# Attention sums as rounded hi and lo products, the fourth projection moved behind the last output, and the first state-space convolution issued one group early

## The diff under test

In the attention, `soft` is split into a hi copy (ScalarE) and a lo remainder (VectorE) in the rounded format, and the sums take two rounded products in place of one full-precision one. The triangle and the ones are copied once to the rounded format. The fourth projection of a group moves behind the last output, and the weight tile is released with the second head's scores of the next group. In the state-space branch `conv(i + 1, 0)` is issued in group i, ahead of the last post step.

```diff
--- before.py
+++ after.py
@@ -907,8 +907,11 @@
         qk = sb("qk", [P, 4, T])
         a = sb("a", [P, 2, Z_COLS])
         soft = sb("soft", [P, 2, Z_COLS])
+        entry.square = soft[:, 1, 0:T]
+        soft_hi, soft_lo = (sb(f"soft_{n}", [P, 2, Z_COLS], F32R) for n in ("hi", "lo"))
+        tri, ones = (sb(n, [P, P], F32R) for n in ("tri", "ones"))
+        soft_hi_done = sem(c, "sb_soft_hi_done")
         wt = sb("wt", [P, 2, Z_COLS])
-        entry.square = sb("square", [P, T])[:, :]
         (v_taken, v_grouped, projected, qk_taken, z_done, ln_steps, soft_done, soft_masked,
          sums_done, wt_done, wt_masked, pv_done, o_taken) = (sem(c, f"sb_{n}") for n in (
              "v_taken", "v_grouped", "projected", "qk_taken", "z_done", "ln_steps",
@@ -951,6 +954,11 @@
                 act.wait_ge(ln_steps, n * 3 + 2)
                 nc.scalar.activation(a[:, p], a[:, p], ACT.Ln, bias=1.0).then_inc(ln_steps, 1)
 
+            def soft_high(n, p):
+
+                act.wait_ge(soft_masked, n * 5 + 4)
+                nc.scalar.copy(soft_hi[:, p], soft[:, p]).then_inc(soft_hi_done, 1)
+
             def weights(n, p, credit=1):
 
                 act.wait_ge(sums_done, n + 2)
@@ -967,6 +975,7 @@
             for j in range(2):
                 split_hi(c, act, uq, j)
             exp_ln(0, 0)
+            soft_high(0, 0)
 
             def body(i, more):
                 for hh in range(4):
@@ -976,8 +985,11 @@
                         for j in range(2):
                             split_hi(c, act, uq + i + 1, j)
                     weights(i * 4 + hh, hh % 2, credit=2 if hh == 0 else 1)
-                    if more and hh == 3:
+                    if hh < 3:
+                        soft_high(i * 4 + hh + 1, (hh + 1) % 2)
+                    elif more:
                         exp_ln(i * 4 + 4, 0)
+                        soft_high(i * 4 + 4, 0)
 
             with act.Fori(0, last) as i:
                 body(i, True)
@@ -1002,6 +1014,14 @@
 
             dve.sem_inc(soft_done, 1)
 
+            def soft_low(n, p):
+
+                dve.wait_ge(soft_hi_done, n + 1)
+                nc.vector.tensor_tensor(soft_lo[:, p], soft[:, p], soft_hi[:, p].bitcast(F32), ALU.subtract
+                                        ).then_inc(soft_masked, 1)
+
+            nc.vector.tensor_copy(tri[:, :], c.neg_tri[:, :])
+            nc.vector.tensor_copy(ones[:, :], c.neg_ones[:, :])
             def take_v(m, j):
                 dve.wait_ge(c.tile_used, 2 * (u0 + m) + j + 3)
                 nc.vector.tensor_tensor(v[:, :, (2 * m + j) * 256:(2 * m + j + 1) * 256],
@@ -1033,6 +1053,7 @@
             nc.vector.scalar_tensor_tensor(soft[:, 0], z[0][:, 0:Z_COLS], 0.0, a[:, 0], ALU.max,
                                            ALU.add).then_inc(soft_done, 1)
             causal(soft[:, 0], soft_done, soft_masked, 0, 1)
+            soft_low(0, 0)
 
             def take_o(i, half):
 
@@ -1043,8 +1064,7 @@
             def body(i, more):
                 for hh in range(4):
                     if more and hh:
-                        for m in ((0,), (1,), (2, 3))[hh - 1]:
-                            take(m, i + 1)
+                        take(hh - 1, i + 1)
                     if more and hh == 0:
                         for j in range(2):
                             split_lo(c, dve, uq + i + 1, j)
@@ -1053,10 +1073,15 @@
                     if hh == 3:
                         take_o(i, 0)
                     causal(wt[:, hh % 2], wt_done, wt_masked, i * 4 + hh)
-                    if hh == 3:
+                    if hh < 3:
+                        soft_low(i * 4 + hh + 1, (hh + 1) % 2)
+                    else:
                         if more:
                             softplus(i * 4 + 4, 0)
+                            soft_low(i * 4 + 4, 0)
                         take_o(i, 1)
+                        if more:
+                            take(3, i + 1)
 
             with dve.Fori(0, last) as i:
                 body(i, True)
@@ -1111,17 +1136,19 @@
 
             def sums(n, hh, frees=0):
                 p = hh % 2
-                pe.wait_ge(soft_masked, n * 4 + 4)
+                pe.wait_ge(soft_masked, n * 5 + 5)
                 for j in (0, 1, 3, 2):
-                    mm = nc.tensor.matmul(z[p][:, z_cols(j)], c.neg_tri[:, :], soft[:, p, z_cols(j)], start=False,
-                                          stop=False, skip_group_check=True)
+                    for part in (soft_hi, soft_lo):
+                        mm = nc.tensor.matmul(z[p][:, z_cols(j)], tri[:, :], part[:, p, z_cols(j)], start=False,
+                                              stop=False, skip_group_check=True)
                     if j < frees:
                         mm.then_inc(c.tile_used, 1)
                 for j in (0, 1, 2):
                     for later in range(j + 1, TC):
-                        mm = nc.tensor.matmul(z[p][:, z_cols(j, (later - j) * P)], c.neg_ones[:, :],
-                                              soft[:, p, z_cols(later)], start=False, stop=True,
-                                              skip_group_check=True)
+                        for part in (soft_hi, soft_lo):
+                            mm = nc.tensor.matmul(z[p][:, z_cols(j, (later - j) * P)], ones[:, :],
+                                                  part[:, p, z_cols(later)], start=False, stop=True,
+                                                  skip_group_check=True)
                 mm.then_inc(sums_done, 1)
 
             def outputs(i, hh):
@@ -1150,10 +1177,12 @@
 
             def body(i, more, first=False):
                 n = i * 4
-                scores(n + 1, 1, first)
+                scores(n + 1, 1, first, frees=0 if first else 2)
                 sums(n, 0)
                 if more:
                     project_chunk(i + 1, 0)
+                if not first:
+                    pe.wait_ge(qk_taken, i * 4 + 4)
                 scores(n + 2, 2)
                 sums(n + 1, 1)
                 outputs(i, 0)
@@ -1164,13 +1193,14 @@
                 outputs(i, 1)
                 if more:
                     project_chunk(i + 1, 2)
-                    project_chunk(i + 1, 3)
-                sums(n + 3, 3, frees=2 if more else 0)
+                sums(n + 3, 3)
                 outputs(i, 2)
                 if more:
-                    pe.wait_ge(qk_taken, i * 4 + 8)
+                    pe.wait_ge(qk_taken, i * 4 + 6)
                     scores(n + 4, 0)
                 outputs(i, 3)
+                if more:
+                    project_chunk(i + 1, 3)
 
             body(0, True, first=True)
             with pe.Fori(1, last) as i:
@@ -1914,7 +1944,7 @@
                                     c.vec[:, bass.ds(i * 2 + j + vec_at("ssd_norm"), 1)], None, ALU.mult).then_inc(y_taken, 1)
 
             def body(i, more, more2):
-                for m in range(4):
+                for m in range(1, 4):
                     conv(i, m)
                     if m == 1 and not (isinstance(i, int) and i == 0):
                         take_y(i - 1)
@@ -1931,6 +1961,9 @@
                     split_lo(c, dve, UB(i + 1), 1, KD * P)
                 pre(i, 3)
                 post(i, 2)
+                if more:
+                    dve.wait_ge(turned, i * 5 + 5)
+                    conv(i + 1, 0)
                 if more2:
                     split_lo(c, dve, UA(i + 2), 0)
                 post(i, 3)
@@ -1986,6 +2019,7 @@
             for u, j, cols in ((UB(0), 1, KD * P), (UA(1), 0, TILE), (UA(1), 1, TILE)):
                 split_lo(c, dve, u, j, cols)
             dve.wait_ge(conv_loaded, 32)
+            conv(0, 0)
             body(0, True, True)
             with dve.Fori(1, last - 1) as i:
                 body(i, True, True)
```

## The computation

```python
def stick_breaking_attention(h, w_in, w_out):      # 512 tokens, 16 heads of 64
    q, k, v = jnp.split(h @ w_in, 3, axis=-1)
    ...
    for blk in range(s // BLOCK):
        z = jnp.einsum('bhtd,bhsd->bhts', qb, kb).astype(jnp.float32) * scale
        log_beta = jax.nn.log_sigmoid(z)
        log_keep = jnp.where(causal, log_beta - z, 0.0)
        later = lax.cumsum(log_keep, axis=3, reverse=True) - log_keep
        weights = jnp.where(causal, jnp.exp(log_beta + later), 0.0)
        outs.append(jnp.einsum('bhts,bhsd->bhtd', weights.astype(vb.dtype), vb))
    ...
def ssd_branch(z, xs, bs, cs, dt, ...):            # 8 groups, 512 channels each (x, b, c)
    xbc = jnp.concatenate([xs, bs, cs], axis=-1)
    xbc = jax.nn.silu(causal_dwconv(xbc, conv_w) + conv_b) * valid
    ...
    y = ssd_chunked_scan(...)
    y = group_rmsnorm(y * jax.nn.silu(z.astype(jnp.float32)), norm_g, SSD_N_GROUPS)
```

## Baseline

| what | value |
|---|---|
| time, median of 3 runs | 4839.27 us (4835.81 to 4861.7) |
| the profiled execution | 4862.61 us, span 4860.8 us |
| PE busy | 4531.6 us, 93% |
| DVE, ACT, POOL busy | 2486.3, 1427.5, 358.0 us (51%, 29%, 7%) |
| attention groups, 473 to 695 us: PE busy | 51.22 of 52, 50.61 of 55, 57.19 of 60, 51.93 of 55 us |
| state-space groups, 64 us each: PE busy, DVE busy | 54.97 and 43.67 us in 2457 to 2521 us |
| mean granted clock of PE | 0.961; 0.92 to 0.95 in three state-space groups |
| mean of ACT's hi copy and of DVE's lo subtraction | 1735 and 2096 ns, most at 128x2048 |
| start to start of 512-column rounded products | 0.23 us |

### Profiler output for the unedited kernel

The page is one execution under the profiler, slowest core; times in us unless marked ns, Lnnn a source line. Parts: engine busy times, 40 slices in busy tenths (PEclk is TensorE's granted clock), DMA queues, the critical chain, the costliest instruction groups (busy, mean ns, idle before and its releaser), DMA issues. The chain is left out here.

```text
span 4860.8 us, 59077 instructions
## 1 busy us (share of the span) xinstructions
PE 4531.6 (93%) x22231; PEld 3782.2 (78%) x22231; DVE 2486.3 (51%) x3529; ACT 1427.5 (29%) x1515; POOL 358.0 (7%) x213
## 2 busy tenths in 40 slices
PE   8999999999997899988887798899999999999997
PEld 7887668888886678877776687677778888888886
DVE  4333334334334543336667333358888885455554
ACT  3222333222221432223333222233333333222222
POOL 0000000000000000001112000000000000333331
PEclk9999999999998699999998899999999999999998
DMA  3332012232231023221111232245555656655653
GB/s 113 101 89 87 26 35 95 92 94 99 92 98 52 0 78 103 86 73 53 52 52 35 65 91 87 72 145 131 137 130 152 194 173 203 212 190 193 196 194 109
DMA packets 502095, 519.82 MB, mean 107 GB/s; under 512 B 24664, under 2 KB 463060, under 8 KB 500964
## 3 DMA queue, kind: packets, MB, share of 16 engines
q1 hardware_dynamic: 501988, 518.41, 34.3%
HBM read 444.94 MB, written 73.40 MB: 107 GB/s over the span
## 5 line engine op out<-in xcount | busy, mean ns | idle before, releaser
L78 DVE TENSOR_TENSOR w_lo<-w_raw,w_hi 128x2048 fp32r<-128x2048 f32 (+2 forms) x322 | 674.4, 2096 | 973.3 <-ACT w_hi L72 973.3
L72 ACT CAST w_hi<-w_raw 128x2048 fp32r<-128x2048 f32 (+2 forms) x322 | 557.8, 1735 | 1319.8 <-PE psum L3027 491.1
L94 PE MATMUL psum<-h_hi,w_hi 128*128 128x512 f32 x1472 | 576.1, 391 | 7.2 <-DVE sb_qk L1017 4.8
L95 PE MATMUL psum<-h_lo,w_hi 128*128 128x512 f32 x1472 | 572.9, 389 | 0.0
L96 PE MATMUL psum<-h_hi,w_lo 128*128 128x512 f32 x1472 | 572.8, 389 | 0.0
L94 PE MATMUL psum<-h_hi_peer,w_hi 128*128 128x512 f32 x1104 | 437.7, 396 | 24.0 <-DVE w_lo L2874 17.4
L96 PE MATMUL psum<-h_hi_peer,w_lo 128*128 128x512 f32 x1104 | 431.2, 391 | 0.0
L95 PE MATMUL psum<-h_lo_peer,w_hi 128*128 128x512 f32 x1104 | 430.8, 390 | 0.0
L3025 PE MATMUL psum<-pr_act_hi,w_hi 128*128 128x512 f32 x1024 | 398.3, 389 | 0.0
L3026 PE MATMUL psum<-pr_act_lo,w_hi 128*128 128x512 f32 x1024 | 398.3, 389 | 0.0
L3027 PE MATMUL psum<-pr_act_hi,w_lo 128*128 128x512 f32 x1024 | 398.3, 389 | 0.0
(11 more groups left out here) (451 smaller groups left out, 7755.2 us busy)
## 6 DMA issues: line engine op xcount, KB each, us to landing
w_raw<-in_ffn_w_gate_up_dram SPq DMA_DIRECT2D x176, 512.0 KB, 4.1
w_raw<-in_peer_u_dram SPq DMA_DIRECT2D x256, 256.0 KB, 4.6
w_raw<-in_peer_v_dram SPq DMA_DIRECT2D x128, 512.0 KB, 4.3
w_raw<-in_w_in_dram SPq DMA_DIRECT2D x64, 512.0 KB, 4.2
peer_hidden<-pr_q SPq DMA_DIRECT2D x64, 512.0 KB, 4.1
peer_gates<-pr_staged SPq DMA_DIRECT2D x8, 4096.0 KB, 12.9
pr_back<-peer_hidden SPq DMA_DIRECT2D x64, 512.0 KB, 6.1
pr_gate<-peer_gates SPq DMA_DIRECT2D x64, 512.0 KB, 7.1
```

The source lines that it names most:

```text
L72: c.nc.scalar.copy(c.hi[:, slot, :cols], c.raw[:, slot, :cols]).then_inc(c.hi_ready, 1)
L78: c.nc.vector.tensor_tensor(c.lo[:, slot, :cols], c.raw[:, slot, :cols], c.hi[:, slot, :cols].bitcast(F32), ALU.subtract).then_inc(c.lo_re ...
L94: c.nc.tensor.matmul(out, w_hi, x_hi, start=(n == 0), stop=False)
L95: c.nc.tensor.matmul(out, w_hi, x_lo, start=False, stop=False)
```

## On the chip

The edit hardly moved the run time (-0.41%).

| | kernel before | changed kernel |
|---|---|---|
| median of 20 runs | 4839.6 us | 4829.88 us |
| lowest, highest | 4835.59, 4865.59 us | 4804.88, 4836.11 us |
| ratio, 95% interval | | 0.9959 (0.9945 to 0.9973) |
| profiled execution | 4862.61 us | 4831.77 us |
| mean granted clock of it | 0.961 | 0.960 |

The change is worth 0.4%, about 10 us, where 43 us were forecast. The times of each kernel lie on two levels. Of the 20 executions of the kernel before, 11 took 4835.6 to 4839.7 us and 9 took 4861.4 to 4865.6 us. Of the changed kernel's, one took 4804.88 us and 19 took 4827.6 to 4836.1 us. Both profiled executions are of the upper level.

What follows compares the result with a forecast made beforehand. TensorE was taken to bound the attention groups. Attention at 19 us and the state-space groups at 24 us sum to 43 us off, giving 4796 us, range 4776 to 4820.

Steps and rivals of the forecast that it cites:

- Every stage that the edits do not touch keeps its length, so 43 us come off the median: Whole kernel: only attention and state-space groups were given gains, 43 us together, for 4796 us; other stages were given no change.
- a slightly lower granted clock: Whole kernel: named as a likelier shortfall, beside half of one gain lost; no size or chance of its own.
- Sums at 2.8 us a head in place of 4.4: Attention, TensorE: 20 rounded products replace full-precision sums, saving 1.6 us a head, 26 us over 16 heads.
- Hi copy and lo remainder at 1.1 and 1.4 us: Attention, between mask and sums: per head ScalarE copies 1280 more columns and VectorE subtracts 1280, about 1.1 and 1.4 us.
- One wait of about 5.4 us at a group's start in place of two of 1.7 to 1.9: Attention group start, TensorE: waits of 1.74 and 1.87 us become one; groups with projections gain 4.7 us, three of them 14.
- The last group, forecast at 5 us gained: Attention's last group: no projection hides the longer chain, yet it was forecast to gain about 5 us.
- The first head: Attention's first head: given no term of its own, counted among the 16 heads saving 26 us.
- The fourth projection behind the last output covers the longer chain: Attention groups: the moved projection covers the added ScalarE copy and VectorE subtraction, about 1.1 and 1.4 us a head.
- The convolution a group early gives 24 us: State-space groups: TensorE's 3.96 us wait for the raw buffer goes; seven groups at about 3.4 us, 24 us.

## Afterwards

### Why the prediction was wrong

The measured gain is 10 us of 4840 (ratio 0.9959, 0.9945 to 0.9973), and 43 were forecast. The main cause is a stage that the change does not touch. Sliding-window attention takes either 152.5 to 153.4 or 178.6 to 181.5 us in the traces, by TensorE's granted clock (0.77 to 0.78 or 0.65 to 0.67 over the stage, with VectorE and ScalarE equally busy). Both traces with the short form are of executions on the lower level (4814.81 and 4804.71 us), and none of the eight with the long form is. By their times 11 of 20 executions of the kernel before had the short form, and only 1 of 20 of the changed kernel. At the same form the change is worth about 32 us; the shift to the long form gives some 22 of them back at the median. Without that shift the median would have been near 4808 us (4840 less 32, an estimate), inside the stated range.

**Every stage that the edits do not touch keeps its length, so 43 us come off the median: the step that failed first.** The sum took 43 us off a median of 4839 us, while its rows came from an execution of 4862.61 us. Those 23 us stood in the table of the kernel before and were put at nothing; a slightly lower granted clock was named as a likely shortfall, without a stage or a price. Of the earlier kernel's executions about half took some 26 us more than the others, and that is the length of one form of the sliding-window attention less the other. That what runs ahead of the stage sets how often each form is met was shown by adding TensorE products ahead of it and changing nothing else. With about 1 us added, none of 10 executions of the changed kernel were on the lower level; with about 2 us, 6 of 10; with about 3 us, 5 of 6, and the median fell from 4829.9 to 4806 or 4807 us. The kernel before went from 13 of 26 to 0 of 10 with 1 us added. The traces part at one wait of TensorE for VectorE's normalised attention weights, 2.0 to 2.5 us long: behind it eight score products take 1.99 us at full clock or 2.86 to 3.78 us at the lower clock, in part or in whole. In the long form this comes back: in the kernel before the next wait, of 2.42 us, is followed by scores of 3.78 us.

**Sums at 2.8 us a head in place of 4.4: nearly right.** They measured 2.9 to 3.0 us at full clock, and full-precision sums 4.4. The forecast's own spacings of 0.23 and 0.11 us, interpolated over the 20 products, add up to 3.0 us and not 2.8.

**Hi copy and lo remainder at 1.1 and 1.4 us: somewhat low.** They took 1.26 and 1.49 us. The two means that were scaled down mix three widths; for 2048 columns alone the kernel before has 1911 and 2323 ns.

**One wait of about 5.4 us at a group's start in place of two of 1.7 to 1.9: right.** It measured 5.30 us, before two of the three groups; before the first of them it was 0.95 us. The three groups with projections gained 12.6 us together (191.7 to 179.1 us between the first sums of the first and of the last group), 14 forecast. About 1.5 us more is lost behind each wait of 5.30 us, since the clock falls to half in it and the first seven projection products start 0.43 us apart and not 0.23.

**The last group, forecast at 5 us gained: wrong.** It lost 3.3 us (30.5 to 33.8 from the sums of its first head to its last output). No projection stands between its heads, so ScalarE's copy of `soft` to the hi part and VectorE's subtraction for the lo remainder are exposed: the sums of its second and fourth head wait 1.66 and 4.00 us for the remainder, where they waited for nothing before. Behind these waits they take 5.2 and 5.3 us in place of 2.9, at the lower clock. With full-precision sums for the last three heads both waits went, but the group came back only to 32.8 us: the sums are longer, and behind a wait of 2.24 us for ScalarE's weights the scores took 4.60 us at the lower clock. How the 3.3 us divide between the longer chain and the clock stays open.

**The first head: left out of the sum.** Its sums wait 7.58 us for the remainder, 4.78 before: 2.8 us lost. With it the attention gave 7 us of 19 between the two profiled executions. With the attention edits alone the kernel took 4853.6 us, 8.7 us under the upper level of the kernel before, and its attention was 9.6 us shorter. These 9 to 12 us that the attention fell short of its forecast are the second part of the miss.

**The fourth projection behind the last output covers the longer chain: right in kind.** With the rounded products alone and the order of before, a group takes 61.7 us, its first sums waiting 4.55 us; with the order changed too, 59.6 to 60.5 us, and they wait for nothing there; before, 63.8. Without the new order the rounded products gave nothing over the whole attention (295.2 us, 294.9 before).

**The convolution a group early gives 24 us: right.** The state-space groups took 499.6 us in place of 522.3, and with the convolution edit alone the kernel took 4812.7 us, 24 us under the lower level of the kernel before. The 3.96 us wait for the raw buffer went; 2.60 us at the next set of channels came, and VectorE did the convolution in the gap before the weight tile.

**Open.** Which form an execution gets, and why the change moved it to the long one, is not explained. Added products change both the moment of entry and what TensorE did before, and a delay without TensorE work was not tried. The moment of entry alone does not sort the traces: stages that began at 1532.8 and 1543.8 us were short, those at 1530.6, 1533.6 and 1540.7 us long. With the convolution edit alone all five executions were on the lower level, though the edit lies behind the sliding-window attention and half would be expected; five of five is chance once in 32, and the program's layout as a cause was not tried. No trace of the kernel before on its lower level was taken; that its short executions differ in the same stage is inferred from the equal step of 26 us.

### What to carry to other kernels

When the runs of one kernel lie on two levels, or the profiled execution is not at the median, find the stage that holds the difference before forecasting: a change ahead of it can move the mix, and here a gain of 32 us showed as 10. Compare level with level. Before a good change is judged by its median, try more than one amount of added work in front of such a stage: here 1 us took the kernel before off its lower level, and 2 or 3 us put the changed one mostly on it. When products get cheaper at the price of longer chains on other engines, count the stretches where nothing covers the chain (first and last group) apart from the steady state.

### What was not expected of the hardware

- A stage has two forms, about 153 and about 180 us, with the same instructions and nearly the same waits up to one of 2.0 us; ten traces show nothing between 153.4 and 178.6 us. The granted clock of TensorE is 0.77 to 0.78 or 0.65 to 0.67 over it, and in short stretches 1.0 or 0.5, that is 2.4 or 1.2 GHz. The Trainium skill, page "TensorE: Matmul & The Clock Gate", section "What's actually happening", says that the clock's monitor runs free of the kernel, so that one kernel measures differently from run to run, and puts the price of the warm-up at its start at under 1% of a typical span. The runs agree that executions of one kernel differ; here the price falls in the middle of the kernel, 26 us of 4840 or 0.5%, more than the 10 us that the whole change was measured at. That the free-running monitor is what picks the form is not shown by any run here.
- With 16 or 24 extra products the kernel was 23 to 24 us faster at the median (4829.88 to 4806.09 and 4806.85 us).
- The same wait is not always followed by the lower clock: behind 2.24 us in the last attention group eight score products took 2.39 us in one trace and 4.60 us in another.
